# A transformer layer for prompt and sample: the sample's output projection in four groups of 32 rows, and its 32 rows packed from there on

### What is the reference?

```python
def post_block(x, mix, w_out, ln1_w, ln1_b, w_up, w_down, ln2_w, ln2_b):
    x = layer_norm(ALPHA * x + jnp.einsum('btm,md->btd', mix, w_out), ln1_w, ln1_b)
    h = jnp.square(jax.nn.relu(jnp.einsum('btd,df->btf', x, w_up)))
    return layer_norm(ALPHA * x + jnp.einsum('btf,fd->btd', h, w_down), ln2_w, ln2_b)

# prompt (8 x 2048 rows) and sample (16 x 16 rows), each:
rq, rk, rv, rg, sq, sk, sv = in_proj(x, pos, w_in)
o_ret, s_new = retention(...)                 # 4 heads of 128
mix = jnp.concatenate([retention_out(o_ret, rg, ret_gn_w),     # GroupNorm and gate, 512 wide
                       sliding_window_attention(...)], axis=-1)  # 8 heads of 64, 512 wide
y = post_block(x, mix, ...)                   # model width 1024, MLP width 4096
```

### What was edited?

The output projection of the sample writes 32 packed rows in four groups of 32 partitions side by side: groups 0 and 1 hold two partial sums of the first 512 columns, groups 2 and 3 those of the second. VectorE adds two parts for each half. The sample's x is loaded into rows 64 to 95 of its tile, where residual, LayerNorm and cast for the MLP now work; its transpose for the MLP is one instead of two, and the copy of the rows, the two memsets of padding and one semaphore wait before loading x fall away. The mixer's output of the sample is transposed by two DMA transposes of 16 rows instead of one of 64. GpSimd gets some waits on its own earlier results.

```diff
@@ -95,6 +95,11 @@
     return 64 if t == NTP else 128
 
 
+def rows_x(t):
+
+    return slice(64, 96) if t == NTP else slice(0, 128)
+
+
 def chunk_index(s, cc):
     return 0 if s == 0 else 2 * s - 1 + cc
 
...
@@ -376,7 +382,7 @@
 
         def n_x(s):
 
-            return 16 * ((s + 1) // 2) if s % 2 else 32 + 16 * (s // 2)
+            return 16 * (s // 2 + 1)
 
         def n_xf(s):
 
...
@@ -388,7 +394,7 @@
 
         def n_mr(s):
 
-            return 16 * (s // 3 + 1)
+            return 16 * (s // 3 + 1) + (16 if s % 3 == 0 else 0)
 
         def n_ms(s):
 
...
@@ -606,17 +612,31 @@
                                                 rhs=Vr[gs, (c - nk + 1 + k) % 8, 0:65], start=(k == 0), stop=(k == nk - 1))
                 ins.then_inc(p_pv, 1)
 
+            def sample_out_proj():
+                pe.wait_ge(d_mr[0], n_mr(0))
+                pe.wait_ge(a_wo, 4)
+                pe.wait_ge(d_wo, 64)
+                pe.wait_ge(g_os, 1)
+                pe.wait_ge(v_pvn, 2)
+                pe.wait_ge(v_S, n_kv(2))
+                for pr in range(4):
+                    for j in range(4):
+                        hf, kc = j // 2, 2 * pr + j % 2
+                        lhsT = mixT[0][:, kc, 0:32] if kc < 4 else swaT[0][:, (kc - 4) * 32:(kc - 3) * 32]
+                        ins = pe.matmul(PB[op_bank(0, hf)][32 * j:32 * j + 32, :], lhsT=lhsT,
+                                        rhs=Wo[:, kc, hf * 512:(hf + 1) * 512], start=(pr == 0), stop=(pr == 3))
+                ins.then_inc(p_op, 2)
+
             def out_proj(s, halves=(0, 1)):
-                R, p = rows_of(tile_of(s)), s % 3
+                if s == 0:
+                    sample_out_proj()
+                    return
+                p = s % 3
                 if s < NS - 1:
                     pe.wait_ge(d_mr[p], n_mr(s))
                 else:
                     pe.wait_ge(v_tr, TR["mix"])
-                if s == 0:
-                    pe.wait_ge(a_wo, 4)
-                    pe.wait_ge(d_wo, 64)
-                    pe.wait_ge(g_os, 1)
-                elif s >= NS - 3:
+                if s >= NS - 3:
                     pe.wait_ge(v_tr, TR["o%d" % s])
                 else:
                     pe.wait_ge(d_ms[p], n_ms(s))
...
@@ -635,13 +655,11 @@
                         pe.wait_ge(v_oadd, 2 * (s - 1) + hf + 1)
                     for kc in range(8):
                         if kc < 4:
-                            lhsT = mixT[p][:, kc, 0:R]
-                        elif s == 0:
-                            lhsT = swaT[0][:, (kc - 4) * 64:(kc - 3) * 64]
+                            lhsT = mixT[p][:, kc, :]
                         else:
                             o = ((kc - 4) % 2) * 256 + ((kc - 4) // 2) * 128
                             lhsT = swaT[p][:, o:o + 128]
-                        ins = pe.matmul(PB[op_bank(s, hf)][0:R, :], lhsT=lhsT, rhs=Wo[:, kc, hf * 512:(hf + 1) * 512],
+                        ins = pe.matmul(PB[op_bank(s, hf)][:, :], lhsT=lhsT, rhs=Wo[:, kc, hf * 512:(hf + 1) * 512],
                                         start=(kc == 0), stop=(kc == 7))
                     ins.then_inc(p_op, 1)
 
...
@@ -936,9 +954,9 @@
 
             def ln_normalise(s):
                 t = tile_of(s)
-                R = rows_of(t)
+                rs = rows_x(t)
                 act.wait_ge(g_lrs, s + 1)
-                act.activation(yacc[0:R, t, :], yacc[0:R, t, :], AF.Identity, bias=nmr[0:R, :], scale=lrs[0:R, :]).then_inc(a_lnn, 1)
+                act.activation(yacc[rs, t, :], yacc[rs, t, :], AF.Identity, bias=nmr[rs, :], scale=lrs[rs, :]).then_inc(a_lnn, 1)
 
             def scale_w_out(kcs):
                 if kcs[0] == 0:
...
@@ -958,7 +976,7 @@
                     act.wait_ge(d_kvs, 64)
                 if n == 8:
                     act.wait_ge(d_kvp, 32)
-                act.copy(x1bf[n % 2][0:R, :], yacc[0:R, t, :]).then_inc(a_x1bf, 1)
+                act.copy(x1bf[n % 2][rs, :], yacc[rs, t, :]).then_inc(a_x1bf, 1)
 
             def relu(u, fc):
                 n, ncol = 8 * u + fc, BCOL[u % 5]
...
@@ -1294,32 +1312,47 @@
                                                    op0=ALU.subtract, op1=ALU.mult)
                 ins.then_inc(v_gn, 1)
 
+            def sample_residual():
+                dve.wait_ge(d_x[0], n_xf(0))
+                dve.wait_ge(p_op, 2)
+                y = [yacc[64:96, NTP, hf * 512:(hf + 1) * 512] for hf in range(2)]
+                for hf in range(2):
+                    dve.scalar_tensor_tensor(y[hf], y[hf], ALPHA, PB[op_bank(0, hf)][64 * hf:64 * hf + 32, :], op0=ALU.mult,
+                                             op1=ALU.add).then_inc(v_sadd, 1)
+                for hf in range(2):
+                    dve.wait_ge(v_sadd, hf + 1)
+                    TT(y[hf], y[hf], PB[op_bank(0, hf)][64 * hf + 32:64 * hf + 64, :], op=ALU.add).then_inc(v_oadd, 1)
+                dve.wait_ge(v_oadd, 2)
+                ln_stats(0)
+
             def residual(s):
+                if s == 0:
+                    sample_residual()
+                    return
                 t = tile_of(s)
-                R = rows_of(t)
                 dve.wait_ge(d_x[s % 3], n_xf(s))
                 for hf in range(2):
                     dve.wait_ge(p_op, 2 * s + hf + 1)
-                    ysl = yacc[0:R, t, hf * 512:(hf + 1) * 512]
-                    dve.scalar_tensor_tensor(ysl, ysl, ALPHA, PB[op_bank(s, hf)][0:R, :], op0=ALU.mult,
+                    ysl = yacc[:, t, hf * 512:(hf + 1) * 512]
+                    dve.scalar_tensor_tensor(ysl, ysl, ALPHA, PB[op_bank(s, hf)][:, :], op0=ALU.mult,
                                              op1=ALU.add).then_inc(v_oadd, 1)
                 dve.wait_ge(v_oadd, 2 * s + 2)
-                if s >= 1:
-                    dve.wait_ge(g_lrs, s)
-                ln_stats(s, yacc[:, t, :], R)
-
-            def ln_stats(n, src, R):
+                dve.wait_ge(g_lrs, s)
+                ln_stats(s)
+
+            def ln_stats(s):
+                t = tile_of(s)
+                rs = rows_x(t)
                 for hf in range(2):
-                    ins = dve.bn_stats(lst[0:R, hf, :], src[0:R, hf * 512:(hf + 1) * 512])
+                    ins = dve.bn_stats(lst[rs, hf, :], yacc[rs, t, hf * 512:(hf + 1) * 512])
                 ins.then_inc(v_lst, 1)
-                dve.wait_ge(v_lst, n + 1)
-                dve.bn_aggr(lmv[0:R, :], lst[0:R, :, :]).then_inc(v_lmv, 1)
+                dve.wait_ge(v_lst, s + 1)
+                dve.bn_aggr(lmv[rs, :], lst[rs, :, :]).then_inc(v_lmv, 1)
 
             def sample_add(u, ti):
                 n = DN0[u] + 2 * ti
                 if u < 5:
                     dve.wait_ge(a_x1bf, X1_ORDER.index(NTP) + 1)
-                    dve.wait_ge(d_xc, 32)
                 else:
                     dve.wait_ge(v_yadd, DN0[u - 5] + 2 * ti + 2)
                 dve.wait_ge(p_dn, n + 2)
...
@@ -1549,29 +1582,40 @@
                     TT(S[:, :, :], S[:, :, :], C("gc").unsqueeze(2).broadcast_to([128, 4, 128]), op=ALU.mult).then_inc(g_S, 1)
 
             def ln_rstd(s):
-                R = rows_of(tile_of(s))
+                rs = rows_x(tile_of(s))
                 pool.wait_ge(v_lmv, s + 1)
+                if s == 0:
+                    pool.wait_ge(g_S, 4)
                 if s >= 1:
                     pool.wait_ge(a_lnn, s)
-                TT(lve[0:R, :], lmv[0:R, 1:2], C("epsl", R), op=ALU.add).then_inc(g_lve, 1)
+                TT(lve[rs, :], lmv[rs, 1:2], C("epsl")[rs, :], op=ALU.add).then_inc(g_lve, 1)
                 pool.wait_ge(g_lve, s + 1)
-                TT(lrs[0:R, :], lve[0:R, :], C("nhalf", R)[:, 0:1], op=ALU.pow).then_inc(g_lrs0, 1)
+                TT(lrs[rs, :], lve[rs, :], C("nhalf")[rs, 0:1], op=ALU.pow).then_inc(g_lrs0, 1)
                 pool.wait_ge(g_lrs0, s + 1)
-                pool.tensor_scalar(nmr[0:R, :], lmv[0:R, 0:1], lrs[0:R, :], -1.0, op0=ALU.mult, op1=ALU.mult).then_inc(g_lrs, 1)
+                pool.tensor_scalar(nmr[rs, :], lmv[rs, 0:1], lrs[rs, :], -1.0, op0=ALU.mult, op1=ALU.mult).then_inc(g_lrs, 1)
+                if s == 0:
+                    pool.wait_ge(g_lrs, 1)
 
             def ln_weight(s):
                 t = tile_of(s)
-                R = rows_of(t)
+                rs = rows_x(t)
                 if s == 0:
                     pool.wait_ge(d_ln1, 32)
+                    pool.wait_ge(g_q, 5)
                 pool.wait_ge(a_lnn, s + 1)
-                TT(yacc[0:R, t, :], yacc[0:R, t, :], lnw_b[0:R, :], op=ALU.mult).then_inc(g_lnw, 1)
+                TT(yacc[rs, t, :], yacc[rs, t, :], lnw_b[rs, :], op=ALU.mult).then_inc(g_lnw, 1)
+                if s == 0:
+                    pool.wait_ge(g_lnw, 1)
 
             def ln_bias(s):
                 t = tile_of(s)
-                R = rows_of(t)
+                rs = rows_x(t)
                 pool.wait_ge(g_lnw, s + 1)
```

(43 more changed lines are left out.)

### What did one profiled run look like?

One profiled execution on the slowest core, in us unless ns is written; L12 is line 12 of the kernel. 1 busy time (PEld: TensorE's weight loads), 2 busy tenths in 40 slices (PEclk: granted clock), 3 DMA queues, 4 the chain that ended last, 5 costly groups with the idle time before them and its releaser, 6 DMA issues.

```text
span 782.7 us, 14422 instructions; the slowest of 8 cores (776.2 to 782.7 us)
## 1 busy us (share of the span) xinstructions
PE 718.7 (92%) x4285; PEld 363.2 (46%) x4351; DVE 384.6 (49%) x940; ACT 276.9 (35%) x612; POOL 443.2 (57%) x557
## 2 busy tenths in 40 slices
PE   0658799999999998999999999999999999999993
PEld 0224355555555555545455554455554545544451
DVE  0225688988988988162111232221131222275877
ACT  0214646666665653433322111112221111344241
POOL 9223477888888797757543433323443213375665
PEclk9989999999999999999999999999999999999997
DMA  9998687887877769632990355200654000011223
GB/s 148 164 216 142 151 203 131 182 154 163 174 161 169 159 103 166 108 69 41 110 186 2 34 65 83 37 1 1 68 74 63 13 1 1 2 54 61 82 88 154
DMA packets 124923, 77.95 MB, mean 100 GB/s; under 512 B 84400, under 2 KB 113200, under 8 KB 124848
## 3 DMA queue, kind: packets, MB, share of 16 engines
q0 software_dynamic: 29856, 25.86, 23.9%
q1 hardware_dynamic: 88800, 34.42, 21.8%
q10 hardware_dynamic: 6192, 16.76, 7.3%
HBM read 71.50 MB, written 9.47 MB: 103 GB/s over the span
## 4 chain that ended last, share of the span: by engine, by line
PE 79%; DMA 6%; DVE 5%; issue 3%; SPq 2%; POOL 1%; ACT 1%; DVEq 0%; another core or an unknown queue 0%; ACTq 0%; POOLq 0%
PE pb L739 27%; PE pb L770 24%; PE pb L449 17%; PE pb L644 7%; DMA WA<-w_in 6%; DVE yacc L1349 2%; DVE yacc L1383 1%; DVE ylst L1355 1%; PE pb L569 1%; PE pb L605 1%; SPq L1827 1%; PE pb L525 1%; PE pb L537 0%; POOL WA L1501 0%; PE pb L505 0%
## 5 line engine op out<-in xcount | busy, mean ns | idle before, releaser
L1721 POOL TENSOR_TENSOR hT<-hr 128x384 bf16<-128x384 bf16 (+2 forms) x160 | 140.7, 883 | 215.6 <-ACT hr L968 214.7
L449 PE MATMUL pb<-WA,xT 128*128 128x512 bf16 (+3 forms) x785 | 180.2, 375 | 36.4 <-DMA WA<-w_in 30.6
L739 PE MATMUL pb<-x1T,WA 128*128 128x384 bf16 (+2 forms) x1114 | 201.3, 339 | 2.8 <-ACT hr L968 2.3
L968 ACT ACTIVATE hr<-pb 128x384 bf16<-128x384 f32 (+2 forms) x160 | 82.5, 517 | 286.9 <-PE pb L739 281.5
L1349 DVE TENSOR_TENSOR yacc<-yacc,pb 128x512 f32<-128x512 f32 x96 | 65.8, 686 | 199.3 <-PE pb L770 199.3
L739 PEld LDWEIGHTS pb<-x1T,WA 128*128 128x128 bf16 x1120 | 108.5, 98 | 93.3 <-issue 7.1
L449 PEld LDWEIGHTS pb<-WA,xT 128*128 128x128 bf16 (+1 forms) x816 | 78.3, 102 | 113.8 <-issue 48.3
L770 PE MATMUL pb<-WB,hT 128*128 128x512 bf16 x500 | 110.4, 379 | 1.1 <-DVE yacc L1349 0.5
L770 PE MATMUL pb<-WA,hT 128*128 128x512 bf16 x500 | 110.4, 379 | 0.6
L770 PEld LDWEIGHTS pb<-WB,hT 128*128 128x128 bf16 x512 | 50.0, 98 | 60.4 <-issue 1.0
L770 PEld LDWEIGHTS pb<-WA,hT 128*128 128x128 bf16 x512 | 50.1, 98 | 59.7
(11 more groups left out here) (155 smaller groups left out, 759.0 us busy)
## 6 DMA issues: line engine op xcount, KB each, us to landing
yacc<-xp ACTq DMA_DIRECT2D x16, 512.0 KB, 5.4
y_p<-yacc SPq DMA_DIRECT2D x15, 512.0 KB, 2.7
WA<-w_up POOLq DMA_DIRECT2D x14, 512.0 KB, 8.8
yacc<-xpt ACTq DMA_DIRECT2D x13, 512.0 KB, 3.8
WA<-w_in POOLq DMA_DIRECT2D x5, 1024.0 KB, 37.3
WA<-w_down POOLq DMA_DIRECT2D x8, 512.0 KB, 7.4
WB<-w_down POOLq DMA_DIRECT2D x8, 512.0 KB, 6.9
yacc<-w_out POOLq DMA_DIRECT2D x2, 1024.0 KB, 49.0
```

The costliest lines, as they stand in the source:

```text
L449: ins = pe.matmul(PB[bank_of(s, name)][0:R, 0:c1 - c0], lhsT=xT[s % 2][:, kc, 0:R], rhs=w_in_sb(name)[:, kc, :], start=(kc == 0), stop=(kc ...
L739: ins = pe.matmul(PB[up_bank(fc)][:, 0:ncol], lhsT=wup(bi, fc // 2)[:, kc, fc % 2 * 128:fc % 2 * 128 + 128], rhs=x1T[b][:, kc, :], start=( ...
L968: act.activation(hr[n % 2][:, 0:ncol], PB[up_bank(fc)][:, 0:ncol], AF.Relu).then_inc(a_hr, 1)
L1721: TT(hT[u % 2][:, fc, 0:ncol], hr[n % 2][:, 0:ncol], hr[n % 2][:, 0:ncol], op=ALU.mult).then_inc(g_hT, 1)
```

### What were the times without the change?

| what | us |
|---|---|
| time, median of 3 | 787.0 (786.91 to 788.26) |
| the profiled execution's own time | 784.83 |
| its span on the slowest core | 782.7 (all cores 776.2 to 782.7) |
| TensorE busy | 718.7 (92%) |
| VectorE busy | 384.6 (49%) |
| ScalarE busy | 276.9 (35%) |
| GpSimd busy | 443.2 (57%) |

### What was predicted before the run?

The prediction took TensorE to bound the first phase from 86.18 us on, almost without a gap. Its terms, 1.1 - 0.5 = +0.6 us, led to a forecast of 787.5 us, range 785.6 to 789.2 us.

### Faster or slower?

Run time stayed within half a per cent, up by 0.3%.

| | before | changed |
|---|---|---|
| time, median of 20 runs each | 786.1 us | 788.03 us |
| ratio of the times | | 1.003 (95% interval 1.0016 to 1.0044) |
| span of the profiled execution, slowest core | 782.7 us | 785.5 us |
| TensorE busy | 718.7 us | 716.9 us |

The changed kernel is slower by 1.3 to 3.5 us (0.0016 and 0.0044 of 786.1 us), 2.4 us at the middle. The two medians lie 1.9 us apart, the averages of the fast runs, without one of 842.87 us before, 2.4 us. The time lies in the predicted range of 785.6 to 789.2 us, but the loss is larger than the +0.6 us of the sum.

The account below looks back on a forecast made before the run.

Parts of the forecast that it names:

- the sum: First phase: +1.1 us for the longer queue less 0.5 us kept of TensorE's saving, +0.6 us in all.
- The second transpose: SyncE's queue ahead of the probabilities' transpose: one more DMA transpose costs about 1.12 us, all on the path, +1.1 us.
- TensorE's saving: Sample's output projection: 16 matmuls side by side in fours take about 0.9 us instead of 3.57 us, 2.7 us less.
- VectorE's lag: Sample's residual: four operations instead of two, a 0.52 us wait falls away, so VectorE leaves it 0.8 us later.
- What is kept of the saving: TensorE's second attention scores in the next stage: VectorE's later result leaves only about 0.5 us of the 2.7 us.
- 1.1 us of slack: Next stage before the change: exponentials ready at 105.82 us, TensorE's second attention scores began at 106.96 us.
- The strongest other side: Later stages: nearly full VectorE carries its 0.8 us on, queue costs over 1.5 us, about 789.2 us; slower by over 0.2%: 0.20.

### Why the prediction's range held and its sum was too small

The prediction saw two opposed effects in the first phase: one more DMA transpose in SyncE's queue on the path (+1.1 us), and a faster projection on TensorE of whose 2.7 us only 0.5 us would be kept, because VectorE's residual grows. The sum was +0.6 us; measured was +2.4 us (1.3 to 3.5 us, ratio 1.003, interval 1.0016 to 1.0044). That the time, 788.03 us, lay in the range of 785.6 to 789.2 us is partly luck: the sum started from 787.0 us, a median of three, and the kernel before then measured 786.1 us; 2.4 us on top of 787.0 us would have been 789.4 us, outside. And the ratio fell where the prediction had put a chance of 0.20, more than 0.2% slower.

The distances below are medians of the eight cores of a profiled execution, counted from the first matmul of the sample's projection where nothing else is said. A stage is one step of the pipeline, about 15 us, that takes each engine one tile further; its attention scores come in two halves, and the second waits for the exponentials of the first.

**The second transpose: right, with its size.** Splitting the transpose of the sample's mixer output alone, in the kernel before, delayed the issue of the probabilities' transpose by 1.04 us and TensorE's attention values by 1.08 us, counted from the first transpose of the mixer output; in the changed kernel the values came 1.21 us later, and with one transpose put back 1.05 us of that returned. A transpose of 16 rows held the queue for 1.18 us, one of 64 rows for 1.17 us (medians of the eight cores, changed kernel and kernel before): the count of transposes is what is paid, not their rows.

**TensorE's saving: right.** The 16 matmuls in four groups took 0.98 us instead of 3.57 us, 2.59 us less where 2.7 us was forecast. The Trainium skill, page "TensorEngine Tiling (Array Packing)", section "Theoretical Speedup", gives up to four times for a small dimension of at most 32; the trace agrees with 3.57 / 0.98 = 3.6 times for the whole projection.

**VectorE's lag: right in size.** Four operations on 32 rows (0.68 to 0.69 us each) replaced two on 64 rows (0.68 us each). VectorE left the residual 1.07 us later, where 0.8 us was forecast (the statistics behind it were ready to be combined at 6.99 us instead of 5.92 us), and the row maximum that the second scores of the next stage hang on was applied 0.85 us later (8.76 us instead of 7.91 us). The Trainium skill, page "VectorE: DVE Perf Modes", section "The TRN2 errata — SBUF-src ops pay a fixed extra latency per instruction", has (N + 151) / 0.96 ns for an fp32 tensor_tensor add, 691 ns at N = 512. The trace agrees, with one operand in PSUM: the two additions on 32 rows took 0.68 and 0.69 us, a tensor_tensor of 512 columns on 128 rows 0.68 to 0.69 us.

**What is kept of the saving: wrong, and this is the step that failed.** The prediction kept 0.5 us and stopped its sum at the second scores of the next stage. Already there only 0.13 us was left (10.58 us after the projection instead of 10.71 us): on the slowest core TensorE stood idle 0.91 us for the PSUM bank that VectorE's first addition frees, 0.54 us for VectorE's rotary products and 0.82 us for the exponentials, 2.27 us together; in the kernel before there was no wait in this stretch. The prediction's own terms, 1.1 us of slack less 0.8 us of lag, would have given 0.3 us. More important, the lag has a second way to TensorE that the sum left out. VectorE's attention output of the stage before was begun 0.86 us later (9.65 us instead of 8.79 us), and its two transposes stand in SyncE's queue ahead of three others and of the probabilities' transpose. They were issued 0.85 us later (10.48 us instead of 9.63 us, the same on seven of the eight cores), and the probabilities' transpose 0.92 us later (17.10 us instead of 16.18 us). Before the change it had landed 1.08 us before TensorE's values began, and values that wait for it begin 0.56 us behind the landing: half a microsecond was to spare. After it, the landing came 1.08 us later (21.44 us instead of 20.36 us), and on seven of the eight cores the values began 0.56 to 0.65 us behind it. So one stage on TensorE had lost its lead: its second scores came 0.7 us later than before (26.41 us instead of 25.69 us), and two stages on 1.2 us later. The timeline of the changed kernel's slowest core shows it in SyncE's queue:

```profile
107.78 2.46 SPq L1897 DMA_TRANSPOSE swaT<-o_sb  x2
110.39 2.69 SPq L1868 DMA_TRANSPOSE sqT<-sqk_tm  x2
113.13 1.23 SPq L1870 DMA_TRANSPOSE skT<-sqk_tm  x1
114.51 1.40 SPq L1884 DMA_TRANSPOSE PTall<-Pall  x1
```

and on TensorE, in the same kernel:

```profile
120.00 0.54 PE L611 MATMUL pb<-Vr,PTall 64*128 64x65 bf16 x24 [0.97 <-ACT Vr L875]
```

The six transposes follow one another from 107.78 us on, when VectorE has delivered. The values that need the last of them begin at 120.00 us after 0.97 us of idling; the profile writes that to a copy of ScalarE of a later tile, which by the program they don't need. The transpose landed about 4.9 us after its issue, at about 119.4 us, 0.56 us before the values, the same distance as on most cores where they waited for it, so it is the transpose that released them.

**The strongest other side.** Slower was put down to a lag carried on through later stages and a queue that costs over 1.5 us, 789.2 us. The lag did carry on; the queue cost 1.2 us and not over 1.5 us. Measured was 788.03 us, nearer to the 787.5 us of the forecast than to 789.2 us, but the loss of 2.4 us fits that side's 2.2 us (789.2 less 787.0) and not the 0.6 us of the sum.

**The main cause.** The loss is the second transpose in SyncE's queue ahead of the projection, 1.2 us, plus VectorE's two added operations behind it, whose lag comes back to TensorE through the same queue and there turns a gain of 2.59 us into a loss. That the two together are the loss is shown by undoing both at once: the kernel then took 0.9988 of the time before (0.9968 to 1.0007), clear of the changed kernel's interval. Each alone is shown by distances only, as the times cannot tell them apart: with one transpose of 64 rows put back the kernel took 1.0016 (0.9994 to 1.0039) of the time before, with the ordinary projection put back 1.0014 (0.9993 to 1.0035), and both intervals reach from no loss to all of it. The first part is firm, 1.0 to 1.2 us in each of the four kernels with two transposes. Of the second only the order of size is: to the second scores two stages on the changed kernel lost 1.2 us (41.87 us instead of 40.69 us), with one transpose put back and the four groups kept 0.5 us (41.23 us), and single cores scatter by a microsecond there; the kernel with both undone stood at 41.54 us without being slower. That 1.2 and 1.2 us add up to the 2.4 us at the middle of the measurement is therefore no proof of the sizes.

**Why TensorE's 2.6 us could not be had.** Taking away VectorE's two additions, which leaves half of the sample's projection out, brought the second scores of the next stage 1.44 us forward, but one stage on only 0.38 us of the 2.59 us was left. There the values wait for the probabilities' transpose on seven of the eight cores, and it landed no sooner than before the change (20.45 us after the projection against 20.36 us), although SyncE's queue had begun its run of six transposes 0.59 us sooner: single transposes ahead of it held the queue for up to 2.7 us. TensorE was busy 98% of the time from 115 to 300 us, on the slowest core of the kernel before as of the changed one, and yet the landing of this transpose had only half a microsecond to spare in the kernel before. Why single transposes hold the queue so long was not isolated.

### What carries over to other kernels?

A saving on the busiest engine in one stage of a pipeline is worth no more than the smallest slack of the others in that stage: before counting it, follow each wait of the next two stages, the ones through a DMA queue too, and take the lag that the change adds off their slack. Here 2.59 us saved met half a microsecond of slack. A DMA transpose costs its slot in the issuing queue, about 1.2 us here for 16, 64 or 128 rows, so two small ones for one are paid in full where a run of issues is on the path. On VectorE, summing partial results of side-by-side groups cost a full operation for each half, 0.69 us for 32 rows as for 128.

### What did the runs show of the hardware that was not expected?

A DMA transpose holds SyncE's queue for nearly the same time whatever its rows. In the changed kernel, between 60 and 300 us on all cores, the medians were 1.18 us for 16 rows, 1.22 us for 64 and 1.19 us for 128 (512 columns each); single ones took up to 3.2 us. The probabilities' transpose, 1536 columns wide, took 1.6 us at the median. A run of six takes 8.1 us (107.78 to 115.91 us). With that the queue was taken 70% of the time from 115 to 300 us, next to 88% for VectorE.

The landing of the probabilities' transpose took 3.3 to 5.6 us from its issue in the same stretch, 3.36 us in one stage of the slowest core before the change and 4.9 us in one of the slowest core after it, which is enough by itself to move TensorE by a microsecond. TensorE's values began 0.45 us behind the landing in the first stage that waits and 0.56 us in later ones (0.64 us on a few), the same on all cores that waited.
